# Decays a head later, diagonal blocks kept in the keys' phase, and three groups of DMAs given to ScalarE's queue, in a hybrid decoder layer

## The diff under test

Five parts. (1) `log_run` gets two buffers and the decays of a head move to the next head's turn; ScalarE's queue stores the rows of running sums and loads them, TensorE's marks in the projection are 14, 34 and 36, and ScalarE's, VectorE's and GpSimd's orders follow. (2) In the keys' phase each `low` is stored by five DMAs, the tile as before and its four 32x32 diagonal blocks into a new table; attention loads all blocks with one DMA, after one weight unit. (3) The 32 stores of inverses are issued by ScalarE in attention's last step, 16 ahead of the copy of sk and 16 between the exponential of z and the copy of sv. (4) The sub-keys are loaded by ScalarE's queue. (5) Between heads 6 and 7, low pieces and splits stand elsewhere, and some waits are for the last V unit's use.

```diff
--- before.py
+++ after.py
+LAST_V = VAL0 + VALUE_UNITS.index((U_V, GH - 1))
@@ wait_slot (SP's loads into the low parts' slots), split_hi (ACT's splits of w_out units)
-            sp.wait_ge(self.s_split_used, ORDER[OUT0])
+            self.wait_used(sp, LAST_V)
...
-            act.wait_ge(self.s_split_used, max(ORDER[OUT0], n + 1 - HI_RING))
+            act.wait_ge(self.s_split_used, max(ORDER[LAST_V] + 1, n + 1 - HI_RING))
@@ delta_keys
-        log_run, decay = sb("log_run", [P, T]), sb("decay", [P, 2, T])
+        log_run, decay = sb("log_run", [P, 2, T]), sb("decay", [P, 2, T])
...
-        BETA_AT, KK_AT, TURN_AT = 16, 28, 30
+        BETA_AT, KK_AT, TURN_AT = 14, 34, 36
@@ load_runs
-            eng.dma_start(log_run[:, :].rearrange(...), rows.partition_broadcast(P)).then_inc(s_log_run, 16)
+            if h > 1:
+                eng.wait_ge(s_diff, h - 1)
+                eng.wait_ge(s_exp_run, h - 1)
+            eng.dma_start(log_run[:, h % 2, :].rearrange(...), rows.partition_broadcast(P)).then_inc(s_log_run[h % 2], 16)
@@ SP
-            sp.wait_ge(s_run_rows, 1)
-            sp.dma_start(dram["run_rows"], run_rows).then_inc(s_run_kept, 16)
-            sp.wait_ge(s_run_kept, 16)
-            load_runs(sp, 0)
 
             def keep_low(h):
                 sp.wait_ge(s_low, h + 1)
                 sp.dma_start(dram["lows"][h], core.low[:, :]).then_inc(core.s_lows, 16)
+                for b in range(SQUARES):
+                    rows, cols = slice(b * SQUARE, (b + 1) * SQUARE), slice(b * SQUARE, (b + 1) * SQUARE)
+                    sp.dma_start(dram["diagonals"][h, b].rearrange("n k i -> k n i"), blocks(core.low[:, :])[rows, :, cols]).then_inc(core.s_lows, 16)
...
-                if h:
+                if h == 2:
+                    keep_low(0)
+                if h > 1:
                     keep_low(h - 1)
@@ PE, loop over h
-                betas, kk, keys = (BETA_AT, KK_AT, TURN_AT) if h > 1 else (28, 40, 42)
...
@@ ACT
             act.activation(run_rows, ROWS_PS, ACT.Copy).then_inc(s_run_rows, 1)
+            act.wait_ge(s_run_rows, 1)
+            act.dma_start(dram["run_rows"], run_rows).then_inc(s_run_kept, 16)
...
             take(1)
+            act.wait_ge(s_run_kept, 16)
+            load_runs(act, 0)
+            load_runs(act, 1)
             scale_keys(0)
+            core.split_hi(act, after(3))
+            tanh(1)
             take_betas(0)
-            exp_runs(0)
-            exp_decays(0)
-            for h in range(1, GH):
-                if h > 1:
-                    take(h)
-                    take_betas(h - 1)
+            squares(1)
+            for h in range(2, GH):
+                take(h)
+                if h > 2:
+                    load_runs(act, h)
+                scale_keys(h - 1)
                 core.split_hi(act, after(h + 2))
-                exp_runs(h)
+                if h == 2:
+                    exp_runs(0)
+                    exp_decays(0)
+                    load_runs(act, 2)
                 tanh(h)
+                exp_runs(h - 1)
+                exp_decays(h - 1)
+                take_betas(h - 1)
                 squares(h)
-                exp_decays(h)
-                scale_keys(h)
+            scale_keys(GH - 1)
+            exp_runs(GH - 1)
+            exp_decays(GH - 1)
             take_betas(GH - 1)
@@ DVE: decays no longer waits for s_exp_run; lows(h) waits for 16 * (SQUARES + 1) * h of s_lows
             columns(0)
-            decays(0)
-            for h in range(1, GH):
+            conv(1)
+            lower(2)
+            silu(1)
+            lower(2)
+            norms(1)
+            columns(1)
+            for h in range(2, GH):
                 more = h + 2 <= GH
                 conv(h)
+                if h == 2:
+                    decays(0)
+                decays(h - 1)
                 if more:
-                    lower(1)
+                    lower(2)
                 silu(h)
-                decays(h)
+                if h == 2:
+                    lows(0)
                 lows(h - 1)
                 norms(h)
                 if more:
                     lower(1)
                 columns(h)
-                lower(2 if more else PIECES)
+                if more:
+                    lower(1)
+            decays(GH - 1)
+            lower(PIECES)
             lows(GH - 1)
@@ POOL: pow of heads 0 and 1, cut(0), then cut(h - 1) and pow of h for h = 2 to 7, cut(7)
@@ attention, SP
-            sp.wait_ge(core.s_lows, 16 * GH)
-            for h in range(GH):
-                for b in range(SQUARES):
-                    sp.dma_start(block_rows(h, b), block_source(dram["lows"], h, b)).then_inc(s_blocks, 16)
-            for c in range(ATT0 + RAW, VAL0 + 2):
+            core.load_unit(sp, ATT0 + RAW)
+            sp.wait_ge(core.s_lows, 16 * (SQUARES + 1) * GH)
+            sp.dma_start(squares.rearrange("p k i -> p (k i)"), dram["diagonals"].rearrange("h b n k i -> (h b n) (k i)")).then_inc(s_blocks, 16)
+            for c in range(ATT0 + RAW + 1, VAL0 + 2):
                 core.load_unit(sp, c)
-            sp.wait_ge(s_steps, LAST_STEP)
-            sp.wait_ge(core.s_zeroed, 16)
-            for h in range(GH):
-                for b in range(SQUARES):
-                    sp.dma_start(block_source(dram["inverses"], h, b), block_rows(h, b)).then_inc(s_kept_inverses, 16)
@@ attention, ACT
                 copied(unit(s, U_MQ), mq[:, :], MQ_PS, s_mq, SCALE)
+                if s == SH - 1:
+                    act.wait_ge(s_steps, LAST_STEP)
+                    act.wait_ge(core.s_zeroed, 16)
+                    keep_inverses(range(GH // 2))
                 copied(unit(s, U_SK), sk[:, :], SK_PS, s_sk)
...
                 act.activation(z[:, :, :], z[:, :, :], ACT.Exp).then_inc(s_att, 1)
+                if s == SH - 1:
+                    keep_inverses(range(GH // 2, GH))
                 copied(unit(s, U_SV), sv[:, :], SV_PS, s_sv)
@@ delta_values, ACT's turn(h)
-                square(h + 1)
                 if h + 2 == GH:
                     core.split_hi(act, unit(GH - 1, M_U))
+                square(h + 1)
@@ delta_values, DVE: between the chunks of head h
                         conv(h + 1, V, (0, 1))
+                        if h + 2 == GH:
+                            lower(PIECES)
                     if more and n == LAST:
                         conv(h + 1, V, (2, 3))
-                        if h + 2 == GH:
-                            lower(PIECES)
@@ mix_out: from SP's first instruction to ACT's first
-            sp.dma_start(keys[:, :, :], dram["peer_keys"].rearrange("p (s k) -> p s k", s=2)).then_inc(s_keys, 16)
+            act.dma_start(keys[:, :, :], dram["peer_keys"].rearrange("p (s k) -> p s k", s=2)).then_inc(s_keys, 16)
@@ a table in device memory
+    dram["diagonals"] = nc.dram_tensor("delta_diagonals", (GH, SQUARES, TB, SQUARE, SQUARE), F32).ap()
```

More of the change, by code:

```diff
@@ L788, in delta_keys @@
             sem("gates_" + n) for n in ("in", "split", "projected", "copied", "turned", "dve", "act", "sums"))
-        s_run_rows, s_run_kept, s_log_run = sem("run_rows"), sem("run_rows_kept"), sem("log_runs_loaded")
+        s_run_rows, s_run_kept, s_log_run = sem("run_rows"), sem("run_rows_kept"), [sem(f"log_runs_loaded{r}") for r in range(2)]
         s_strict, s_zero_tile = sem("strict_mask"), sem("zero_tile")
@@ L827, in load_runs @@
             rows = dram["run_rows"].rearrange("(b h) p -> h b p", h=GH)[h]
-            eng.dma_start(log_run[:, :].rearrange("p (b n) -> p b n", b=TB), rows.partition_broadcast(P)).then_inc(s_log_run, 16)
+            if h > 1:
+                eng.wait_ge(s_diff, h - 1)
+                eng.wait_ge(s_exp_run, h - 1)
+            eng.dma_start(log_run[:, h % 2, :].rearrange("p (b n) -> p b n", b=TB), rows.partition_broadcast(P)).then_inc(s_log_run[h % 2], 16)
         @block.sync
@@ L923, in _ @@
             mm.then_inc(s_g_turned, 1)
-            project(1, (20, TURN_AT))
+            project(1, (20, 30))
             turn_keys(0)
-            project(1, (TURN_AT, 40))
+            project(1, (30, 40))
             pe.wait_ge(s_g_dve, 6)
@@ L934, in _ @@
             for h in range(1, GH):
-                betas, kk, keys = (BETA_AT, KK_AT, TURN_AT) if h > 1 else (28, 40, 42)
-                project(h + 1, (0, betas))
+                project(h + 1, (0, BETA_AT))
                 turn_betas(h - 1)
-                project(h + 1, (betas, kk))
+                project(h + 1, (BETA_AT, KK_AT))
                 products(h - 1)
-                project(h + 1, (kk, keys))
+                project(h + 1, (KK_AT, TURN_AT))
                 turn_keys(h)
-                project(h + 1, (keys, SPLIT_MM))
+                project(h + 1, (TURN_AT, SPLIT_MM))
             core.project_plain(pe, bank[:, 6, 0:OWN], SQ0, core.act_own[:, :, PAD:PAD + OWN])
@@ L1087, in decays @@
             def decays(h):
-                dve.wait_ge(s_log_run, 16 * (h + 1))
```

(20 more changed lines are left out.)

11 lines of the change are left out of this document (4 added, 7 removed).

## The computation

```python
k = l2_normalize(silu(causal_conv(h @ w_k)))               # per head, [512, 128]
g = cumsum(log_decay per chunk of tokens); beta = sigmoid(...)
decay = exp(where(tril, g[..., :, None] - g[..., None, :], -inf))
lower = where(strict, (k * beta) @ k.T * decay, 0)         # per chunk
a_mat = lower + eye                                        # solved for u and w
...
s1 = einsum('thd,kd->thk', q[:, :, 0], keys1)              # product keys (the sub-keys)
v1, i1 = top_k(s1, 16)                                     # the same for s2
out = sum over the chosen experts e of gate_e * gelu(x . u_e) * v_e
```

## Where the time went without the edit

| | us |
|---|---|
| the three runs | 1133.45, 1135.34, 1187.07 (median 1135.34) |
| the profiled execution, device time | 1131.89 |
| its span on the slowest core (core 2) | 1129.9 |
| spans of the eight cores | 1116.1 to 1129.9 |

### One profiled run, no edit

How to read it: one execution, slowest core, us unless ns; L and a number is a source line. 1 busy time by engine, 2 the same in 40 slices (tenths; PEclk the granted TensorE clock), 3 DMA queues, 4 the chain that set the end, 5 groups by cost and what they waited for, 6 DMA issues and landing times. The chain is left out here.

```text
span 1129.9 us, 11476 instructions; the slowest of 8 cores (1116.1 to 1129.9 us)
## 1 busy us (share of the span) xinstructions
PE 837.9 (74%) x4118; PEld 601.1 (53%) x4118; DVE 664.5 (59%) x1368; ACT 269.0 (24%) x569; POOL 249.8 (22%) x228
## 2 busy tenths in 40 slices
PE   3899679897899989999999876995344634443454
PEld 2686557785788868888888645981011111011111
DVE  6864365643253114666666743856768586777566
ACT  4585344532132122222221401110101010110000
POOL 1000122110333220000000100556243433424210
PEclk9999989998699998999999988997666767766668
DMA  9708243414521424555455898799999999999995
GB/s 290 271 37 303 77 105 135 142 57 111 215 86 66 152 96 154 181 184 184 182 186 182 273 335 298 231 330 330 337 343 328 343 343 336 333 343 339 331 338 206
DMA packets 56056, 257.51 MB, mean 228 GB/s; under 512 B 14368, under 2 KB 18752, under 8 KB 27200
## 3 DMA queue, kind: packets, MB, share of 16 engines
q0 software_dynamic: 18432, 134.23, 34.8%
q1 hardware_dynamic: 29264, 112.33, 28.6%
q10 hardware_dynamic: 8304, 10.23, 3.4%
HBM read 247.31 MB, written 9.45 MB: 227 GB/s over the span
## 5 line engine op out<-in xcount | busy, mean ns | idle before, releaser
L377 PE MATMUL bank<-act_hi,w_hi 128*128 128x512 f32 x384 | 163.0, 424 | 13.7 <-DVE w_lo L362 12.8
L377 PE MATMUL bank<-act_lo,w_hi 128*128 128x512 f32 x384 | 161.7, 421 | 0.0
L2311 PE MATMUL bank<-w_raw,mixes 128*64 128x512 f32 x144 | 89.7, 764 | 95.3 <-ACT mixes L2356 68.0
L377 PE MATMUL bank<-act_hi,w_lo 128*128 128x512 f32 x384 | 159.9, 416 | 0.0
L2311 PE MATMUL bank<-act_hi_raw,mixes 128*64 128x512 f32 x112 | 77.9, 840 | 96.2 <-ACT mixes L2356 67.3
L403 PEld LDWEIGHTS bank<-act_own,w_raw 128*128 128x128 f32 x768 | 111.2, 203 | 15.0 <-ACT pre_q L1828 5.1
L403 PE MATMUL bank<-act_own,w_raw 128*128 128x64 f32 (+1 forms) x768 | 110.6, 279 | 6.4 <-ACT pre_q L1828 5.0
L2311 PEld LDWEIGHTS bank<-w_raw,mixes 128*64 128x64 f32 x144 | 22.7, 172 | 160.4 <-issue 82.9
L2311 PEld LDWEIGHTS bank<-act_hi_raw,mixes 128*64 128x64 f32 x112 | 18.8, 186 | 150.1 <-issue 75.7
L377 PEld LDWEIGHTS bank<-act_hi,w_hi 128*128 128x128 f32 x384 | 75.3, 196 | 29.8 <-issue 17.7
L377 PEld LDWEIGHTS bank<-act_hi,w_lo 128*128 128x128 f32 x384 | 75.7, 197 | 14.6 <-issue 1.2
(11 more groups left out here) (372 smaller groups left out, 1549.2 us busy)
## 6 DMA issues: line engine op xcount, KB each, us to landing
w_raw<-in_w_values SPq DMA_DIRECT2D x24, 1024.0 KB, 7.0
w_raw<-in_w_att SPq DMA_DIRECT2D x16, 1024.0 KB, 7.5
w_raw<-in_w_mem_kv SPq DMA_DIRECT2D x8, 1024.0 KB, 12.2
w_raw<-in_w_keys SPq DMA_DIRECT2D x8, 1024.0 KB, 10.0
w_raw<-in_w_mix SPq DMA_DIRECT2D x8, 1024.0 KB, 5.8
w_raw<-in_w_out SPq DMA_DIRECT2D x6, 1024.0 KB, 6.9
w_raw<-in_peer_wq SPq DMA_DIRECT2D x6, 1024.0 KB, 25.9
act_lo_raw<-in_peer_wq SPq DMA_DIRECT2D x4, 1024.0 KB, 19.8
```

What stands on the lines that cost most here:

```text
L377: mm = pe.matmul(out, w, x, start=(m == 0), stop=(m == SPLIT_MM - 1))
L2311: mm = pe.matmul(bank[0:OWN, 4 + d, :], mixes[:, e % RING, :], cols(V_PLACES[e % V_SLOTS][0], d), start=False, stop=(e == STEPS - 1))
```

## Timing with the edit

Faster: a run takes 2.5% less time than it did.

The changed kernel takes 1107.11 us (median of 4 runs, 1105.34 to 1107.27) beside 1135.64 for the kernel before: a ratio of 0.9752, interval 0.9732 to 0.9771, or 28.5 us less. The ratio is of fast runs and leaves out the one of 1187.07 us, which lies over 4% above the others. The forecast was 1105. That agreement is in part luck: it hides two large misses of opposite sign, and the profile shows both.

A forecast was written before the change was run, and what follows sets the result against it. DMA engines (share 0.93) bound the stretch after the first scores; TensorE's holds ahead were what could be won. Terms -9.6 + 1.2 - 17.8 + 3.4 - 1.4 - 6.1 = -30.3: 1131.9 to 1101.6 profiled, 1105 median; range 1091 to 1122.

The forecast's parts named there:

- "What goes" in the keys' phase: Keys' phase: with decays a head later, TensorE's holds of 9.21 and 3.37 us go.
- "What is late next": Keys' phase, head 2: new 6.6 us hold, projection at 153.0; landing L after the five stores' last issue taken as 4.
- B: Keys' phase gains nothing, as the stores land after 10.8 us; 1116 us, chance 0.16.
- E: Keys' phase: small-piece stores land so late that every head waits; 1171 us at a landing of 20, chance 0.05.
- "The other four heads": Keys' phase, heads behind the head 2 hold: 15.3 us each for 15.69, 61.2 in all; low clock 4.5 more.
- The end of the keys' phase: Four more stores issued after the last low, which the barrier waits for: +1.2 us (0 to 1.9).
- Attention's first step: Weight unit issued sooner, so the 11.48 us hold for the copy of sv and low clock go: -17.8 us.
- Attention's last step: Sixteen stores ahead of the copy of sv delay TensorE 0.7 to 3.4 us, taken as +3.4; earlier sixteen hidden.
- Heads 6 to 7: Between these heads, low pieces ahead of two taps end 1.55 us sooner: -1.4 us (-3.3 to +1.0).
- Sub-keys: First scores: sub-keys by ScalarE's queue arrive before the queries are copied: -6.1 us (0 to -6.1).
- Rival C: First scores: sub-keys stay late, as the 16 DMA engines are at 0.99 then; 1111 us, chance 0.10.
- rival D: Gain hidden by query-weight transfers until about 700; first gather at most 9.9 us earlier; 1125 us, chance 0.06.

The follow-up runs named there:

- Part 1 alone: Kernel before with only the decays a head later, running sums by ScalarE's queue and new marks: 1114.4 us.
- The run without diagonals: Changed kernel with one store per low tile and 32 block loads behind the one weight unit, no table of diagonal blocks: 1102.8 us.
- the stores on SP and no diagonals: Changed kernel with all 32 stores of inverses issued by SP and no table of diagonal blocks: 1096.8 us.
- the run with the blocks first: Changed kernel with the one load of all diagonal blocks ahead of the weight unit: 1108.3 us.
- the run with later loads: Changed kernel, but SP issues the four 1 MB loads of values' weights only after ScalarE's copy of sk: 1101.4 us.
- the run that isolated it with little scatter: Changed kernel with stores on SP, no diagonals table, head 1's lows moved, and heads 6 to 7 as before: 1089.1 us.
- the run with the lows moved: Changed kernel, but VectorE makes the lows of head 1 at the end of its turn of head 2: 1104.8 us.

## Afterwards

### Why the prediction came out, step by step

- **"What goes" in the keys' phase: right.** The 9.21 and 3.37 went as the step said. Part 1 alone shows it with nothing else changed.
- **"What is late next", the hold at head 2: right, and close.** 6.27 us for 6.6 (5.5 as the median of the cores), projection at 153.88 for 153.0, L 3.2 for 4. One detail was missed: 1.79 of it is TensorE's wait for the first `lows` ahead of the products, before any store. The rivals B and E, which lived on a long L, are out.
- **"The other four heads": 15.3 us each, the term that was mis-sized.** It measured 14.41, and 16.62 for the first, behind the hold: 59.84 for the forecast's 61.2 + 4.5 of low clock, 5.9 too much. The forecast took the mean of before, 15.69, and this mean held two turns of 16.5, at the lower clock that the windows above show. After, the hold per head is 1.36, not 1.9, and none of the last three turns is longer than 14.41. Low clock behind the hold at head 2 cost 2.4 and not 4.5. With the median core the phase gave -15.8 for -8.4.
- **The end of the keys' phase, +1.2: right in the hold** (2.56 for 0.97 before the barrier, 1.6 more), and 1.7 of low clock behind it was not in the step. But the term didn't add to the time: from the last projection's start to attention's it was 26.05 us, and 26.06 before, as the clock in that stretch was 1.00 and before 0.93. The run without diagonals has both back to 0.96 and an earlier start by 3.4.
- **Attention's first step, -17.8: right** in the hold and its spare time, and 1.7 too large: with the stores on SP and no diagonals the stage is 162.4 - 146.3 = 16.1 shorter. The step spoke of the weight unit's place; the run with the blocks first shows that one issue for 32 would have been enough too.
- **Attention's last step, +3.4: wrong.** The sentence that failed is "the 16 earlier ones run while ScalarE waited for the copy of sk", together with "SP, free of the 32 stores, loads the values' weights sooner; nothing waited for these". The second spoiled the first: SP issued three of its four loads from 336.4 to 337.7, beside ScalarE's stores, which began at 336.5, and the stores took 18.0 us for 9.3. The runs put the whole of part 3 at 10.5 us in the stage and 11.8 in the time, three times the term. Its first half is 5.5 (the run with later loads); the second half, whose hold of 2.35 was within the bounds, is the other 5.0, with its low clock.
- **Heads 6 to 7, -1.4: not confirmed, and the step missed a wait.** It counted the low pieces and the taps, and not the `v_beta` that stands behind the pieces on VectorE: 2.3 us of hold there, with 1.3 to 2.6 left at the low pieces, took the place of the 3.30. The stage was 2.3 shorter after, but it differs by as much between kernels in which this part is the same (254.0 to 257.8), and the run that isolated it with little scatter shows 0.8 us (1089.1 for 1088.3), inside the intervals of both.
- **Sub-keys, -6.1: right in kind, -6.9 in the stage, and -8.6 when undone in the changed kernel.** Rival C fell, and rival D too: the scores came 26.6 us sooner (697.3 to 670.7), the first gather 27.1 (707.0 to 679.9) and the end 25.6 (1124.0 to 1098.4).

The sum came out near the time by luck: the keys' phase gave 7.4 us more than its term and attention 10.3 less. Of these 10.3, 7.1 come by part 3, 1.7 by the first step, and 1.5 by the longer barrier in front of it (147.8 for 146.3, with the diagonals and without, both with the stores on SP). For the sub-keys, the rule that the forecast took from the Trainium skill, "DMA: Bandwidth & Descriptors", section "Issuing engines are not separate DMA queues", that starting DMAs on several engines saves only the time to start them, would have left them late; 27.4 us by SP against 9.3 and 7.7 by the two other queues decide against it here. By the same section the time to start a DMA is usually small beside the DMA; here one issue of 6.2 us held ScalarE, and with it TensorE. The Trainium skill, "DMA: Bandwidth & Descriptors", section "Specifications", says that transfers under 512 bytes take a read-modify-write, and the forecast took this to speak for late landings; the stores in 128-byte pieces landed after 1.5 to 9.7 us, with a median of 1.8, beside 2.0 to 10.8 for the whole tiles of the earlier trace rows.

### What to carry to other kernels

When a group of DMA issues moves from one queue to another, look at what the first queue will now start sooner, and whether it runs beside the moved group: issues that took 0.6 us by themselves took up to 6.2 here beside another queue's loads. Put small transfers that something waits for in a queue without large ones ahead of them, and keep groups of issues off an engine whose next instruction releases TensorE. When work moves ahead on an engine, look at everything that it now stands ahead of, and not only at what it was moved for. A sum that agrees with the measured time says little about its terms; a table of the same stages for both kernels and an undo of each part does.

### What the hardware showed that was not expected

One issue of a store of inverses took 0.57 us on ScalarE's queue (16 in 9.07, with SP's loads held back). With three 1 MB loads issued by SP beside them, 16 took 18.0 us, and the longest alone 6.2; over the eight cores 16.4 to 19.1, against 9.0 to 9.6 with SP's loads held back. On SP, 32 such issues took 18.9 and 18.7. The five stores of a low tile landed 3.2 us after the last issue at head 2, and one head later 8.8 us after it (162.10 against 153.3 in the run with the lows moved), with a 1 MB load and the key ends issued behind them. The small pieces are not what it takes: in the run of part 1 alone (core 2) the single whole-tile store of that head landed after 9.0, where the median of all is 2.2. Why the second set landed that much later was not taken apart.
